# A two-layer hybrid mixer block: 32 modulation tiles moved from TensorE to VectorE and ScalarE

**Profile.** How to read it: one execution, slowest core, us unless ns; L and a number is a source line. 1 busy time by engine, 2 the same in 40 slices (tenths; PEclk the granted TensorE clock), 3 DMA queues, 4 the chain that set the end, 5 groups by cost and what they waited for, 6 DMA issues and landing times. The chain is left out here.

```text
span 2998.2 us, 38375 instructions
## 1 busy us (share of the span) xinstructions
PE 2828.2 (94%) x15368; PEld 2308.8 (77%) x15368; DVE 1502.5 (50%) x2348; ACT 1233.9 (41%) x2155; POOL 165.9 (6%) x188
## 2 busy tenths in 40 slices
PE   6999999999999999999999999999998899999998
PEld 4887786778778778888888878777566676788887
DVE  4258753446553445664344443873446544554444
ACT  4434434434553443544233344443445544442222
POOL 0022210000000000000000000230000000000000
PEclk8999999999999999999999999999999999999999
DMA  5122231032222223243333232224031130423332
GB/s 207 57 101 96 92 138 54 22 105 76 75 84 78 67 95 120 92 141 113 112 112 112 78 107 71 84 85 138 11 96 50 43 102 22 151 85 98 93 97 91
DMA packets 84817, 273.59 MB, mean 91 GB/s; under 512 B 9520, under 2 KB 9776, under 8 KB 83888
## 3 DMA queue, kind: packets, MB, share of 16 engines
q1 hardware_dynamic: 74896, 229.84, 23.6%
q0 software_dynamic: 9760, 41.50, 4.3%
HBM read 245.07 MB, written 26.22 MB: 90 GB/s over the span
## 5 line engine op out<-in xcount | busy, mean ns | idle before, releaser
L717 PE MATMUL slot<-Hh,wh 128*128 128x512 f32 (+1 forms) x2384 | 869.9, 366 | 30.6 <-DVE wl L1849 9.2
L717 PE MATMUL slot<-Hh,wl 128*128 128x512 f32 (+1 forms) x2384 | 836.1, 352 | 0.0
L717 PE MATMUL slot<-Hl,wh 128*128 128x512 f32 (+1 forms) x2384 | 835.5, 351 | 0.0
L717 PEld LDWEIGHTS slot<-Hh,wh 128*128 128x128 f32 x2384 | 452.7, 190 | 99.0 <-issue 25.8
L1849 DVE TENSOR_TENSOR wl<-raw,wh 128x1024 fp32r<-128x1024 f32 (+1 forms) x332 | 379.6, 1144 | 289.2 <-ACT wh L1328 286.5
L1328 ACT ACTIVATE wh<-raw 128x1024 fp32r<-128x1024 f32 (+1 forms) x332 | 323.2, 974 | 435.8 <-PE slot L717 356.5
L717 PEld LDWEIGHTS slot<-Hh,wl 128*128 128x128 f32 x2384 | 452.0, 190 | 61.5
L717 PEld LDWEIGHTS slot<-Hl,wh 128*128 128x128 f32 x2384 | 453.2, 190 | 58.6 <-issue 6.0
L717 PE MATMUL slot<-Uh,wh 128*128 128x512 f32 (+1 forms) x776 | 273.9, 353 | 0.0
L717 PE MATMUL slot<-Ul,wh 128*128 128x512 f32 (+1 forms) x776 | 273.4, 352 | 0.0
L717 PE MATMUL slot<-Uh,wl 128*128 128x512 f32 (+1 forms) x776 | 273.0, 352 | 0.0
(11 more groups left out here) (258 smaller groups left out, 3847.1 us busy)
## 6 DMA issues: line engine op xcount, KB each, us to landing
raw<-w_dram SPq DMA_DIRECT2D x204, 512.0 KB, 3.5
raw<-w_gate_dram SPq DMA_DIRECT2D x64, 512.0 KB, 3.6
ada_g_raw<-ada_dram POOLq DMA_DIRECT2D x48, 512.0 KB, 3.8
ada_g_raw<-ada_dram SPq DMA_DIRECT2D x32, 512.0 KB, 3.8
raw<-w_merge_dram SPq DMA_DIRECT2D x64, 256.0 KB, 2.8
g_kept<-logits_out SPq DMA_DIRECT2D x32, 384.0 KB, 2.3
SS<-g_kept SPq DMA_DIRECT2D x32, 384.0 KB, 3.6
ada_first<-ada_dram SPq DMA_DIRECT2D x8, 1024.0 KB, 17.8
```

The source lines that it names most:

```text
L717: return pe.matmul(dst, lhsT, rhs, start=start, stop=stop)
```

**Starting point.**

| | before |
|---|---|
| median of 3 runs | 2999.7 us (2998.19 to 2999.82) |
| profiled execution, its own time | 3000.03 us |
| span of its trace | 2998.2 us |
| TensorE busy | 2828.2 us, 94% |
| VectorE busy | 1502.5 us, 50% |
| ScalarE busy | 1233.9 us, 41% |
| mean granted TensorE clock | 0.991 of full |

**Computes.**

```python
sc = jax.nn.silu(c)
scc = jax.nn.silu(c_ctx)
for l in range(DEPTH):                                                    # DEPTH = 2
    mod = jnp.split((sc @ ada_w[l] + ada_b[l])[:, None, :], 6, axis=-1)   # ada_w[l]: 1024 x 6144
    mod_c = jnp.split(scc @ ada_w[l] + ada_b[l], 6, axis=-1)
    h = modulate(rmsnorm(x, norm1_w[l]), mod[0], mod[1])                  # 512 latent tokens
    hc = modulate(rmsnorm(xc, norm1_w[l]), mod_c[0], mod_c[1])            # 256 context tokens
    ...                                         # one projection, four token mixers A, B, C, D
    x = x + mod[2] * gated_merge([ya, yb, yg, yd], p[4], w_branch[l], w_o[l])
    x = x + mod[5] * sqrelu_mlp(modulate(rmsnorm(x, norm2_w[l]), mod[3], mod[4]), mlp_w1[l], mlp_w2[l])
    ...                                         # the same for the context tokens in layer 0
```

**Change tried.** Layer 0's other 32 tiles no longer use TensorE. Their weights are stored output-major like layer 1's. In 32 named jobs VectorE multiplies the weight tile by both condition rows and ScalarE sums each row, straight into `mod`. The jobs are ten projections of branch C, the eight of branch D, seven output jobs and seven jobs of the MLP's first group. The condition rows are read back from memory three times instead of once. Layer 1's first 16 tiles move to the second half of the MLP's first group. The row for rotation in branch D and the two product rows have new places, and the bias of the tiles is added in four pieces.

```diff
-        ada_prod = [at(f"ada_prod{k}", [2, D_MODEL], f32, (R_S + 7) * ROW + k * 2 * D_MODEL * 4) for k in range(2)]
+        ada_prod = [at(f"ada_prod{k}", [2, D_MODEL], f32, (R_S + 4) * ROW + (k + 1) * 2 * D_MODEL * 4) for k in range(2)]
...
+        FIRST_D = sum(N_PROJ[b] + LATER_GATES[0][b] + KT for b in BRANCHES[:-1])
+        ADA_JOBS = list(range(2, 10)) + [11, 12] + list(range(FIRST_D, FIRST_D + KT)) + list(range(FIRST_FF - KT, FIRST_FF - 1))
+        ADA_JOBS += list(range(FIRST_FF + 2, FIRST_FF + KT + 1))
...
-        ADA_STEPS = {"first": [x for x in range(2, 2 * KT) for _ in range(2 if x in (9, 12) else 1)],
+        ADA_STEPS = {"first": [x for x in range(KT, 2 * KT) for _ in range({KT: 1, 12: 3}.get(x, 2))],
...  # SyncE, after the weights of the next job
+                if jobs - 1 in ADA_JOBS:
+                    ada_tile(ADA_JOBS.index(jobs - 1))
...
+            def ada_tile(t):
+
+                sp.wait_ge(ada_read.sem, ADA_FIRST + max(t - 1, 0))
+                sp.dma_start(ada_g_raw[t % 2][:, :, :], w_ada[ADA_FIRST + t]).then_inc(ada_g_full[t % 2].sem, 16)
...  # GpSimd, called ahead of branch C, after the tables of branch D, and ahead of the output jobs
+            def condition_rows():
+
+                rows_in = cs_kept.rearrange("s p k -> s (p k)").unsqueeze(0).to_broadcast([P, 2, D_MODEL])
+                pool.dma_start(cs_rows[:, :, :], rows_in).then_inc(cs_back.sem, 16)
...  # TensorE, in later_gate and, alike, in whole_gate_context
-                    if part == 0 and layer == 0 and g > 0:
-                        pe.wait_ge(ada_g_copied.sem, g)
-                        if g > 1:
-                            pe.wait_ge(column_read.sem, g - 1)
-                    if part == 1:
-                        modulation_in(later_ada, ada_g_full[g % 2], ada_g_raw[g % 2])
-                        if g > 0:
-                            mm(later_cols, mod_g_t[(g - 1) % 2][:, :], sel)
...  # ScalarE
-                act.activation(mod_g_t[g % 2][:, :], bank[:, CTX:CTX + P], ACT.Copy).then_inc(ada_g_copied.sem, 1)
-                if g > 0:
-                    act.activation(mod[:, ADA_FIRST + g - 1, :], bank[:, CTX + P:CTX + P + 2], ACT.Copy).then_inc(column_read.sem, 1)
...  # ScalarE, in begin_job behind high(n + 1)
+            def first_layer_sum(layer, n):
+
+                if layer or n not in ADA_JOBS:
+                    return
+                t = ADA_JOBS.index(n)
+                act.wait_ge(ada_read.sem, w.next(ada_read, 1 + (0 if t else ADA_FIRST)))
+                for side in range(2):
+                    row = ada_prod[t % 2][:, side, :]
+                    ins = act.activation(row, row, ACT.Copy, accum_out=mod[:, ADA_FIRST + t, side:side + 1])
+                ins.then_inc(ada_summed.sem, 1)
...  # VectorE, in begin_job ahead of low(n + 1)
+            def first_layer_product(layer, n):
+
+                if layer or n not in ADA_JOBS:
+                    return
+                t = ADA_JOBS.index(n)
+                if n in (ADA_JOBS[0], FIRST_D, FIRST_FF - KT):
+                    dve.wait_ge(cs_back.sem, w.next(cs_back))
+                full = ada_g_full[t % 2]
+                dve.wait_ge(full.sem, w.next(full))
+                if t >= 2:
+                    dve.wait_ge(ada_summed.sem, w.next(ada_summed))
+                tile = ada_g_raw[t % 2][:, :, :].rearrange("p k n -> p (k n)").unsqueeze(1).to_broadcast([P, 2, D_MODEL])
+                dve.tensor_tensor(ada_prod[t % 2][:, :, :], cs_rows[:, :, :], tile, ALU.mult).then_inc(ada_read.sem, 1)
```

More of the change, by code:

```diff
@@ L233, in build @@
         offset += 2 * D_MODEL * 4
-        mod_g_t = [at(f"mod_g_t{k}", [P], f32, offset + k * P * 4) for k in range(2)]
-        offset += 2 * P * 4
         logits_out = at("logits_out", [T], f32, offset)
@@ L274, in build @@
         later = slot[3][:, SEQ:2 * SEQ]
-        later_ada, later_cols = later[:, CTX:CTX + P], later[:, CTX + P:CTX + P + 2]
         beside = slot[3][:, 0:SEQ]
@@ L298, in build @@
         logits_back = [sig(f"logits_back{k}", unit=16) for k in range(2)]
-        part_done, ada_g_copied, column_ready, column_read = sig("part_done"), sig("ada_g_copied"), sig("column_ready"), sig("column_read")
+        part_done = sig("part_done")
         gate_ready, z_read = sig("gate_ready"), sig("z_read")
@@ L465, in build @@
         RSTD = {"A": [XS[:, 3, :], XS[:, 4, :]], "D": [SS[:, 2, :], SS[:, 3, :]]}
-        ROT = {"A": SS[:, 10, :], "B": SS[:, 7, :], "D": SS[:, 11, :]}
+        ROT = {"A": SS[:, 10, :], "B": SS[:, 7, :], "D": SS[:, 12, :]}
         def rotated(branch, kind, j):
@@ L502, in home @@
             return n % 2
-        ADA_STEPS = {"first": [x for x in range(2, 2 * KT) for _ in range(2 if x in (9, 12) else 1)],
+        FIRST_D = sum(N_PROJ[b] + LATER_GATES[0][b] + KT for b in BRANCHES[:-1])
+        ADA_JOBS = list(range(2, 10)) + [11, 12] + list(range(FIRST_D, FIRST_D + KT)) + list(range(FIRST_FF - KT, FIRST_FF - 1))
+        ADA_JOBS += list(range(FIRST_FF + 2, FIRST_FF + KT + 1))
+        assert len(ADA_JOBS) == N_GATE
+        ADA_STEPS = {"first": [x for x in range(KT, 2 * KT) for _ in range({KT: 1, 12: 3}.get(x, 2))],
                      "loop": [x for x in range(2 * KT) if x % 4 < 3], "last": list(range(ADA_LAST))}
@@ L613, in _ @@
                         weights(w_gate[layer * N_GATE + len(gate_jobs) - 1], KT)
-                        if j > 0:
-                            ada_tile(layer, len(gate_jobs) - 2)
                     first = BRANCHES.index(b) * KT
@@ L620, in _ @@
                             weights(w_merge[layer * N_GATE + first + x], BK)
-                        if x == 0:
-                            ada_tile(layer, len(gate_jobs) - 1)
                         if x == 1:
@@ L669, in _ @@
                 tables("C", layer)
+                if layer == 0:
+                    pool.wait_ge(cs_packed.sem, w.next(cs_packed))
+                    for side in range(2):
+                        pool.dma_start(cs_kept[side], cs[:, side * KT:(side + 1) * KT]).then_inc(cs_saved.sem, 16)
+                    pool.wait_ge(cs_saved.sem, w.next(cs_saved, 2))
+                    pool.wait_ge(mod_done.sem, w.next(mod_done, FIRST_PIECES))
+                    condition_rows()
                 for b, after in zip(BRANCHES, BRANCHES[1:] + "M"):
@@ L690, in _ @@
                         tables(after, layer)
[L691 to L694, removed]
+                        if layer == 0 and after == BRANCHES[-1]:
+                            condition_rows()
                     else:
                         if layer == 0:
-                            pool.wait_ge(cs_saved.sem, w.next(cs_saved, 2))
-                            rows_in = cs_kept.rearrange("s p k -> s (p k)").unsqueeze(0).to_broadcast([P, 2, D_MODEL])
-                            pool.dma_start(cs_rows[:, :, :], rows_in).then_inc(cs_back.sem, 16)
+                            condition_rows()
                         per = KT // X_PIECES
@@ L831, in two_jobs @@
                             last.then_inc(job_done.sem, 1)
[L833 to L839, removed]
             def ones_sum(where, src, n, release, first=True, last=True):
@@ L857, in chain_over, with later_gate @@
                     pe.wait_ge(*slots.last(key))
-            def later_gate(layer, g, part, first_k, end_k):
+            def later_gate(layer, part, first_k, end_k):
                 if first_k == 0:
@@ L896, in whole_gate_over, with whole_gate_context @@
                 jobs[0] += 1
-            def whole_gate_context(g):
+            def whole_gate_context():
                 w_high, w_low = weights()
@@ L919, in whole_gates_begin, with whole_gates_end @@
                     whole_gate_over(last)
-            def whole_gates_end(layer, first_g):
+            def whole_gates_end(layer):
                 if layer:
@@ L925, in whole_gates_end, with later_over @@
                 else:
-                    whole_gate_over(whole_gate_context(first_g))
+                    whole_gate_over(whole_gate_context())
                 parts_done[0] += 2
-            def later_over(layer, g):
+            def later_over():
                 pe.wait_ge(logits_copied.sem, parts_done[0])
[L932 to L938, removed]
             def norm_sum(n):
@@ L1051, in branch_c @@
                         output(h - 1)
-                    whole_gates_end(layer, level_gate(layer, h, 3 * h) - WHOLE_GATES[layer])
+                    whole_gates_end(layer)
                     pe.wait_ge(inter_qk.sem, w.next(inter_qk))
@@ L1078, in branch_c @@
                             for step in more:
-                                later_gate(layer, level_gate(layer, h, step[0]), *step[1:])
+                                later_gate(layer, *step[1:])
                             pe.wait_ge(*slots.last(("level", 1 - where)))
@@ L1097, in branch_c @@
                 output(C_HEADS - 1)
```

(48 more changed lines are left out.)

7 lines of the change are left out of this document (removed).

**Effect.** Change in run time: -0.2%.

| | before | changed |
|---|---|---|
| median, 20 runs each | 2999.93 us (2995.19 to 3007.22) | 2994.11 us (2987.90 to 3000.80) |
| ratio of the medians | 1 | 0.998, 95% interval 0.9973 to 0.9988 |
| profiled execution, its own time | 3000.03 us | 2992.82 us |
| span of its trace | 2998.2 us | 2991.2 us |
| busy: TensorE, VectorE, ScalarE | 2828.2, 1502.5, 1233.9 us | 2811.3, 1573.8, 1296.2 us |

What follows compares the result with a forecast made beforehand. TensorE was taken to bound the kernel. 2999.7 us, minus 26 for removed TensorE work, plus 5 for filler turning idle and 3 for small stalls, gave about 2982 us, range 2972 to 2995.

Steps and rivals of the forecast that it cites:

- TensorE bounds the stretch: In the stretch with the first layer's branches, TensorE, busy 882.83 of 930 us at full granted clock, sets the pace.
- 5 us off for filler that turns idle: In gate parts beside softmax rows or recurrence levels, shorter TensorE filler becomes idle time; 5 of the 26 us are lost.
- Added work is nearly free: About 73 us more on VectorE and 70 to 80 on ScalarE fit into their jobs; small stalls cost 3 us.
- Those jobs have room: VectorE and ScalarE are busy 30.25 and 45.10 of 115 us at the first projection, 92.52 and 72.46 of 140 in MLP.
- One MLP job gets three products: In the MLP's first group, one job with three products is among the small stalls given 3 us together.
- The way to the other side: Each of 32 products delays its job's weight split or readers by 1 us or more: about 3006 us; slower had chance 0.08.

**Why the prediction was right in direction and wrong in size.**

**Main cause.** The kernel became 6 us faster and not 18 mainly because the 17 of 32 tiles whose TensorE work lay in branch C gave nothing. About 13.6 us of work left that stretch, and it took 279.8 us after 279.1. Most of the work had filled time in which TensorE would have waited for ScalarE and VectorE anyway: its idle time in the stretch rose from 21.1 to 31.1 us. The other 4 us were given back by slower products, as TensorE's clock fell to half behind the lengthened waits. The test is direct for the stretch: with TensorE work of the removed kind, results unused, put back in all 17 gates of branch C, it took 279.2 us against 279.1 us for the changed kernel beside it, with 20.9 us idle against 30.7. The whole kernel with that work took 2988.1 us against 2993.8 us, so it was not slower; where these 5.7 us come from is open (below).

**TensorE bounds the stretch (failed).** The prediction took 882.83 busy of 930 us at full clock to mean that the branches are bound by TensorE. That is an average over stages. In the branches after C it held: 12 us of work gone, 11.7 us gained (8.8 in a second execution). In C it did not: TensorE's gate products are filler between the steps of a recurrence that ScalarE and VectorE pace. In each head, 8.2 us passed from the channel sum to the copy of the gate with and without the modulation, and TensorE's wait for it went from 2.1 to 3.1 us. With these products doubled instead, in the kernel before, 13.6 us of added work cost 5.5 us in branch C.

**5 us off for filler that turns idle (the mis-sized term).** This step had the mechanism and named its place, "a chain on VectorE or ScalarE ends last". In branch C alone it measured 14 us: 10.0 us more idle time and 4.3 us of slower products, where the step counted 5 us for idle time and nothing for what an added wait does to the clock. The mean granted clock of the runs went from 0.991 to 0.987. Behind four waits of branch C it read 1.00 before and 0.54, 0.50, 0.59 and 0.58 after. Among runs of one kernel, 0.001 of mean clock goes with 2.1 us (129 runs of seven kernels, each kernel by itself), so the 0.0042 to 0.0048 between the two kernels are about 9 to 10 us. An estimate from this brings both to a clock of 0.990: 3003.7 us before, 2987.0 changed, a gain of 17 us, of which 18 were forecast. The two traces give the same size another way. In the whole span TensorE's idle time rose by 9.9 us (170.0 to 179.9), near the 5 and 3 us allowed for idle time and stalls, and its busy time fell by 16.9 us where 26 us of work had gone, which leaves 9 us of slower products. It is the clock that the sum left out. By the Trainium skill, "TensorE: Matmul & The Clock Gate", section "Terms", the penalty is the throttled time times the share of pulses withheld; 0.001 of 3000 us is 6 us at half clock, for which that gives an estimate of 3 us. The runs' 2.1 us is less; on the reading here, which no run tests, TensorE would have waited for part of it anyway, and the measurement decides.

**Added work is nearly free (held in most places).** The prediction gave 3 us for it. With the 32 products and 64 sums cut to 8 elements the kernel took 2988.6 us, 5 us less than the changed one (interval 0.3 to 6.5), and its clock was 0.0004 to 0.0009 higher. At equal clock the difference is 1.5 us, an estimate by the same slope. No wait of TensorE for the three reloads of the condition rows shows anywhere. "Those jobs have room" did not hold in the second half of the MLP's first group: with two double products a job took VectorE and ScalarE 8.84 us, where a job took 8.34 us before. The average of 92.52 and 72.46 busy of 140 us hid that.

**One MLP job gets three products (right place, too small).** It was one item of the 3 us; by itself it costs about 5 us. TensorE waits 3.2 us and then runs some 3 us at half clock. With that tile moved to a projection of branch C, so that no job has more than two, the wait and the fall of the clock are gone and the kernel takes 2989.4 us, 4.4 less than the changed one, though branch C's stretch is 3.4 us longer by it. Part of the reason is the number of buffers: the third tile's load can start only behind the first product of the same job, and the third product waits 2.16 us for it. The rest is the work itself, 2.3 us for the product and 2.1 us for its sums; moving the whole tile does not separate the two.

**The way to the other side (did not happen).** By this rival, 1 us or more of stall with each product would have made 3006 us. TensorE's busy time in the projections of branch C, where ten of the products are, stayed at 108.68 of 115 us.

**What stays open.** In branch C idle time and slow time cannot be cleanly separated, since a slow stretch shortens the wait behind it. At equal clock (the estimate above) the kernel with all 17 gates filled stands at 2991.4 us and the changed one at 2987.0, so the 13.6 us of work are worth about 4 us without the clock. A filler sized to keep the clock up at least cost was not tried. All four kernels edited from the changed one were 4 to 6 us faster than it, two of them with no TensorE work put back, and between the traces of the one with all 17 gates filled and the changed one the difference lies outside branch C. So a rival stands for the 5.7 us of the whole kernel: that any edit shifts where the clock falls. Two places show such falls without an edit. Behind a wait of 2.8 us at 66 us, ahead of every edited place and the same in all eight traces, the clock stood at 0.50 to 0.57 in six and at 1.00 in the two with work put back, which then reached branch C's recurrence 2 us earlier. In the other branches, waits of 1.3 to 2.3 us that all kernels share were followed by half clock in some traces and not in others. Why is not known.

**What to carry to other kernels.**

Work that a bounding engine does between the steps of another engine's chain is filler: before counting its removal as gain, read the wait right behind it. If there is one already, the work comes back as idle time, and a longer wait can cost TensorE its clock for the work that follows, so compare the granted clock in the windows behind those waits. And when work is spread over jobs, look at the job that gets most of it and not at the average of the stage, and count its tiles against the buffers that hold them.

**What the runs showed of the hardware.**

TensorE's clock fell behind waits that were not long. Behind branch C's waits of 2.4 to 3.1 us it stood at 0.50 to 0.67 in all eight windows of two executions of the changed kernel. Behind waits of 1.4 to 2.1 us there it fell in 3 of 12, in three executions of other kernels: none of four before the change, two of four with work put back in five gates, one of four with work in all 17.

Over all waits of TensorE of 1.3 us or more from 60 to 1400 us, in the eight traces, the mean granted clock of the 3.5 us behind the wait was:

| wait, us | waits | at 0.50 to 0.71 | at 1.00 |
|---|---|---|---|
| 3.1 to 3.75 | 17 | 17 | 0 |
| 2.8, at 66 us | 8 | 6 | 2 |
| 2.4 | 4 | 4 | 0 |
| 2.0 to 2.3 | 33 | 17 | 16 |
| 1.4 to 1.7 | 21 | 0 | 21 |
| 1.3 | 23 | 10 | 13 |

So the length of the wait alone does not decide: waits of 1.3 us were followed by half clock more often than those of 1.4 to 1.7, which stand in other places of the kernel. One of the former, in the kernel before, ends at 629.73 us, and another of 1.07 us had ended only 2.4 us ahead of that, at 627.30; a single wait is not all that TensorE did before the clock fell. Behind the wait that ends at 240.36 us in the changed kernel, half clock lasted 3.4 us, which is up to 1.7 us of work lost; behind the wait in the MLP's first group it lasted 5.9 us in the second execution. The mean clock goes with much of the spread between runs of one kernel. The 27 runs of the kernel before that shared a chip went from 2993.0 us at a mean clock of 0.994 to 3009.4 us at 0.989, with a correlation of -0.89.
